# One cast of a whole weight unit on ScalarE in place of two casts of its halves

## The chip, the core and the metric

The kernel runs on one core of a Trainium2 chip. The metric is the device time of one execution in microseconds (us); lower is better. Four compute engines matter here, each with its own program and its own queue, in order: TensorE (PE in the profile, its weight loads PEld), VectorE (DVE), ScalarE (ACT) and GpSimd (POOL). SyncE (SP) issues nearly all DMA transfers. The engines meet only at semaphores: an instruction waits until a counter has reached a value, and another raises it when it ends.

## What is computed

The reference runs two transformer-like stacks of two layers each over 256 tokens of width 1024. The first stack has four kinds of attention and a gated feed-forward block, the second two feed-forward blocks around a mixer of a short convolution and trailing means. All the weight goes into matrix products with the 256 rows of activations. Cut to its frame:

```python
for l in range(DEPTH):                       # first stack, DEPTH = 2
    z = rmsnorm(x, g_pre_mix[l]) @ w_in[l]   # then four attentions -> mix
    x = x + rmsnorm(mix @ w_out[l], g_post_mix[l])
    h = rmsnorm(x, g_pre_ffn[l])
    x = x + rmsnorm((silu(h @ w_gate[l]) * (h @ w_up[l])) @ w_down[l], g_post_ffn[l])
for l in range(DEPTH):                       # second stack
    x = x + 0.5 * rms_norm(swiglu(rms_norm(x, ffn1_pre[l]), gate_up1, down1), ffn1_post[l])
    x = x + rms_norm(hybrid_mixer(rms_norm(x, mix_pre[l]), ...), mix_post[l])
    x = x + 0.5 * rms_norm(swiglu(rms_norm(x, ffn2_pre[l]), gate_up2, down2), ffn2_post[l])
```

The weights are float32. The kernel writes each factor as a high part (`fp32r`, fewer bits) and a low part (what the high part leaves out), and makes each product of three matmuls: high by high, low by high, high by low.

## The kernel before

**Weight units.** The weights of the whole program are cut into 304 units of up to 128 x 2048 numbers (1 MB), numbered `g` = 0, 1, 2, ... in the order in which TensorE uses them. A unit takes this way:

1. SyncE loads it into one of R = 3 buffers `raw` (L776). The load of unit g waits until the low part of unit g - 3 is complete.
2. ScalarE copies it into one of W = 4 buffers `whi` as the high part (`cast`, L1078). It waits for the load and until TensorE has done with unit g - 4 for both token tiles.
3. VectorE subtracts and writes the low part into `wlo` (`low_part`, L1596).
4. TensorE multiplies, for token tile 0 first (`step(0, k)`) and two units later for tile 1 (`step(1, k - 2)`).

Of each unit there are two halves of 1024 columns. ScalarE casts them in two operations: `hi_a(g)` holds the waits and the first half, `hi_b(g)` the second. Each raises `hi_done` by 1. VectorE's `lo(g, e)` waits for `hi_done` to reach 2g + e + 1, makes the low part of half e, and raises `split_done` by 1. TensorE waits for `hi_done` (`high_ready`) and for `split_done` (`split_ready`) half by half. Six units have another shape: four of the latents (2 x 712 columns) and two of the up projections (512 columns, and 768 on 96 rows).

**Order.** Nothing is scheduled by a tool: each engine's program is written out. `refill(freed)` calls `hi_a` and `hi_b` of unit `freed + 4` in a row. At three kinds of places other ScalarE work stands between the two halves: at the start (`hi_a(3)`, the eviction and squares of the latents of tile 0, `hi_b(3)`), and twice in `boundary`, which ends each of the ten stages: `hi_a(last - 1 + W)`, the squares of tile 1's result (`square_y`, L1126), `hi_b` of the same unit; then `square_x` (L1151), `hi_a(last + W)`, the turned activations of tile 1 (L1143, L1134), `hi_b`.

**VectorE around a boundary.** In order: the low parts of the unit before the last refill, `scaled` of tile 0 (L1624 twice), `residual` (L1640 twice), in most stages a block transposition of half of x (`turn_x`, L1647), `gained` (L1657), the low part of the last piece of the feed-forward block for tile 1 (`f_low`, L1741, raises `flo`), then `turned_lo` (L1668, L1664, raises `alo`), and the same for tile 1. TensorE turns x through the array (L2401) between its last `down` steps (L2386 to L2388), waits for `flo` ahead of the last `down` step but one of tile 1, and for `alo` ahead of the next stage.

**Names in the rows.** L1279 and L1282 are the eviction and the squares of the latents, L1826 their scaling on VectorE, L1914 the eviction of turned keys, L2628 the scores, L2438 a matmul of a 256-column unit, L2418 one of a 512-column unit, L2885 the first matmul of the pool groups of the second mixer.

Of the kernel before, what the change touches and what calls it, by code (L numbers as in the profile page):

```python
# [15 lines left out]
P = 128  # L16
# [28 lines left out]
LAT0, MQ0, MV, DQ0, UPS, DV, FQ0, FV = 0, 2, 4, 5, 7, 8, 9, 11  # L45
# [8 lines left out]
def base1(l):  # L54
    return U1 * l
# [6 lines left out]
def mixer2(l):  # L62
    return base2(l) + IN_2


def used(g):

    return g + 1 - sum(1 for l in range(LAYERS) if mixer2(l) + PG <= g)
# [145 lines left out]
def build(nc, A, held, held_piece, held_qk, held_x, held_p, out):  # L214
    with ExitStack() as ctx:
# [3 lines left out]
        def sem(name):  # L219
            return ctx.enter_context(nc.semaphore(name))  # L220
# [173 lines left out]
        hi_done, split_done = sem("hi_done"), sem("split_done")  # L394
# [677 lines left out]
        def _(act):  # L1072
# [1 line left out]
            act.dma_start(posi[:, :], A["positions"].rearrange("a (t p) -> p (a t)", p=P),  # L1074
                          allow_slow_non_contiguous=True).then_inc(pos_loaded, 16)

            def cast(g, c0, n, rows=P):
                return nc.scalar.activation(whi[g % W][0:rows, c0:c0 + n], raw[g % R][0:rows, c0:c0 + n], ACT.Copy  # L1078
                                            ).then_inc(hi_done, 1)

            def hi_a(g):
                if g == 0:
                    act.wait_ge(first_loaded, 16)
                else:
                    act.wait_ge(loaded[g % R], 32 * (g // R + 1) - (16 if g % R == 0 else 0))
                if g >= W:
                    freed = g - W
                    l = [l for l in range(LAYERS) if mixer2(l) + PG == freed]
                    if l:
                        act.wait_ge(pg_done, 4 * l[0] + 4)  # L1090
                    else:
                        act.wait_ge(done[1], used(freed))
                l = [l for l in range(LAYERS) if g in (base1(l) + LAT0, base1(l) + LAT0 + 1, base1(l) + UPS)]
                if not l:
                    cast(g, 0, 1024)
                elif g == base1(l[0]) + UPS:
                    cast(g, 0, 512)
                else:
                    cast(g, 0, 2 * LAT)

            def hi_b(g):
                if g == 0:
                    act.wait_ge(loaded[0], 16)
                l = [l for l in range(LAYERS) if g in (base1(l) + LAT0, base1(l) + LAT0 + 1, base1(l) + UPS)]
                if not l:
                    cast(g, 1024, 1024)
                elif g == base1(l[0]) + UPS:
                    cast(g, 512, 768, QRH)
                else:
                    cast(g, 2 * LAT, 2 * LAT)  # L1110

            def refill(freed):
                g = freed + W
                if g <= LAST:
                    hi_a(g)
                    hi_b(g)
# [37 lines left out]
            def boundary(s, last, after_squares, after_refill, first_eviction):  # L1154
# [8 lines left out]
                if s + 1 < STAGES:  # L1163
                    if s not in BY_CHUNK:
                        turned_hi(0, 0, s + 1)
                    if s + 1 not in MOVED_X:
                        turned_hi(0, 1, s + 1)
                    hi_a(last - 1 + W)
                square_y(1, 0, s, last)
                square_y(1, 1, s, last)  # L1170
                if s + 1 < STAGES:
                    hi_b(last - 1 + W)
                    square_x(0, s + 1)
                    if last + W <= LAST:
                        hi_a(last + W)
                    if s in BY_CHUNK:
                        turned_hi(1, 0, s + 1)
                    if s + 1 in MOVED_X:
                        moved_gained(0, s + 1)
                    if s not in BY_CHUNK:  # L1180
                        turned_hi(1, 0, s + 1)
                    if last + W <= LAST:
                        hi_b(last + W)
                    turned_hi(1 if s + 1 not in MOVED_X else 0, 1, s + 1)
                    first_eviction()
                    square_x(1, s + 1)
# [1787 lines left out]
```

## Time and profile before

| | |
|---|---|
| median of three runs | 1730.62 us (1729.38 to 1731.65) |
| the profiled execution, its own time | 1730.42 us |
| its span in the trace | 1728.7 us, so 1.7 us lie around it |
| TensorE busy | 1719.3 us |
| VectorE busy | 1234.5 us |
| ScalarE busy | 925.4 us |
| ScalarE's casts (L1078), 608 | 607.5 us, 1045 ns each |
| VectorE's low parts (L1596), 608 | 717.3 us, 1216 ns each |
| granted TensorE clock | 0.999 of full speed |

A row of the profile names the line, the engine, the operation and what it writes and reads. Busy time is the sum over an engine's operations; the idle time ahead of an operation is told with what ended it. Matmuls are pipelined: each is shown with 389 ns, while the next of its size starts 227 ns after it when nothing holds it (12 in 2.72 us in the chain of waits). So a gap of TensorE of up to 0.16 us is not seen as idle time, and must be read from the starts.

### The profile page before, as it was taken

How to read it: one execution, taken by the hardware profiler on the slowest of the kernel's cores; microseconds unless marked ns; L12 is line 12 of the kernel's file. 1: busy time of each engine (PE TensorE's matmuls, PEld its weight loads, DVE VectorE, ACT ScalarE, POOL GpSimd, SP SyncE). 2: the span in 40 equal slices, each digit the busy share in tenths (PEclk: the TensorE clock that was granted, in tenths of full speed). 3: DMA queues.
4: the chain of work that ended last, by engine and by line, in shares of the span. 5: the costliest groups of instructions: out<-in, count | busy, mean ns of one | idle time of the engine just before them, and what ended most of it. 6: DMA issues, size and time to landing. Idle time of an engine off the chain costs nothing.

```text
span 1728.7 us, 22123 instructions
## 1 busy us (share of the span) xinstructions
PE 1719.3 (99%) x8069; PEld 1427.0 (83%) x8069; DVE 1234.5 (71%) x1583; ACT 925.4 (54%) x1436; POOL 119.9 (7%) x263
## 2 busy tenths in 40 slices
PE   9999999999999999999999999999999999999998
PEld 7888888888888888888888888888888888888887
DVE  8986656998655766666986866676656797686665
ACT  6765445767444554455564554455445556455443
POOL 6300000321000100000000000000000100000000
PEclk9999999999999999999999999999999999999999
DMA  8658775666777678768676687768786777668773
GB/s 272 207 188 255 230 233 189 205 225 212 230 237 228 214 241 255 235 206 275 225 255 206 218 252 231 228 210 250 241 255 209 267 227 252 210 218 249 231 221 121
DMA packets 352924, 393.89 MB, mean 228 GB/s; under 512 B 90576, under 2 KB 281584, under 8 KB 352560
## 3 DMA queue, kind: packets, MB, share of 16 engines
q1 hardware_dynamic: 350336, 384.73, 70.9%
q0 software_dynamic: 2176, 7.75, 1.4%
q8 instruction: 64, 1.05, 0.3%
q14 instruction: 44, 0.36, 0.1%
q10 hardware_dynamic: 304, 0.01, 0.0%
HBM read 358.34 MB, written 34.08 MB: 227 GB/s over the span
## 4 chain that ended last, share of the span: by engine, by line
PE 93%; DVE 2%; DMA 2%; ACT 1%; SPq 0%; issue 0%; POOL 0%; DVEq 0%; POOLq 0%; ACTq 0%
PE Dp L2418 26%; PE Gp L2418 19%; PE Tp L2418 19%; PE Dp L2386 8%; PE Dp L2388 8%; PE Dp L2387 8%; PE Dp L2438 2%; DVE wlo L1596 1%; DMA held_piece<-inner 1%; PE Gp L2628 1%; DMA stage<-held_piece 1%; ACT whi L1078 0%; DMA raw<-in_w_in 0%; PE Tp L2401 0%; PE Dp L2659 0%
## 5 line engine op out<-in xcount | busy, mean ns | idle before, releaser
L1596 DVE TENSOR_TENSOR wlo<-raw,whi 128x1024 fp32r<-128x1024 f32 (+1 forms) x608 | 717.3, 1216 | 259.5 <-ACT whi L1078 258.9
L1078 ACT ACTIVATE whi<-raw 128x1024 fp32r<-128x1024 f32 (+1 forms) x608 | 607.5, 1045 | 347.4 <-PE Dp L2418 94.5
L2418 PE MATMUL Dp<-whi,a_hi 128*128 128x512 f32 (+1 forms) x668 | 179.0, 389 | 0.6 <-DVE a_lo L1668 0.4
L2418 PE MATMUL Dp<-whi,a_lo 128*128 128x512 f32 (+1 forms) x668 | 178.9, 388 | 0.0
L2418 PE MATMUL Dp<-wlo,a_hi 128*128 128x512 f32 (+1 forms) x668 | 176.9, 387 | 0.0
L2418 PEld LDWEIGHTS Dp<-wlo,a_hi 128*128 128x128 f32 x668 | 124.9, 188 | 25.2
L2418 PEld LDWEIGHTS Dp<-whi,a_hi 128*128 128x128 f32 x668 | 123.2, 188 | 26.7 <-DVE a_lo L1668 1.5
L2418 PEld LDWEIGHTS Dp<-whi,a_lo 128*128 128x128 f32 x668 | 124.3, 188 | 24.6
L2386 PE MATMUL Dp<-whi,b_hi 128*128 128x512 f32 (+1 forms) x364 | 144.5, 397 | 0.0
L2388 PE MATMUL Dp<-whi,b_lo 128*128 128x512 f32 (+1 forms) x364 | 141.5, 389 | 0.0
L2387 PE MATMUL Dp<-wlo,b_hi 128*128 128x512 f32 (+1 forms) x364 | 141.4, 389 | 0.0
L2418 PE MATMUL Gp<-whi,a_lo 128*128 128x512 f32 x480 | 129.8, 390 | 0.0
L2418 PE MATMUL Gp<-wlo,a_hi 128*128 128x512 f32 x480 | 128.4, 389 | 0.0
L2418 PE MATMUL Tp<-whi,a_hi 128*128 128x512 f32 x480 | 128.4, 389 | 0.0
L2418 PE MATMUL Gp<-whi,a_hi 128*128 128x512 f32 x480 | 128.3, 389 | 0.0
L2418 PE MATMUL Tp<-whi,a_lo 128*128 128x512 f32 x480 | 128.3, 389 | 0.0
L2418 PE MATMUL Tp<-wlo,a_hi 128*128 128x512 f32 x480 | 128.3, 389 | 0.0
L2418 PEld LDWEIGHTS Gp<-wlo,a_hi 128*128 128x128 f32 x480 | 90.1, 188 | 18.8
L2418 PEld LDWEIGHTS Tp<-whi,a_hi 128*128 128x128 f32 x480 | 90.1, 188 | 18.8
L2418 PEld LDWEIGHTS Tp<-whi,a_lo 128*128 128x128 f32 x480 | 90.1, 188 | 18.8
L2418 PEld LDWEIGHTS Gp<-whi,a_hi 128*128 128x128 f32 x480 | 90.1, 188 | 18.7
L2418 PEld LDWEIGHTS Tp<-wlo,a_hi 128*128 128x128 f32 x480 | 90.1, 188 | 18.7
(298 smaller groups left out, 2224.2 us busy)
## 6 DMA issues: line engine op xcount, KB each, us to landing
raw<-in_ffn_w_gate_up SPq DMA_DIRECT2D x176, 512.0 KB, 5.0
raw<-in_w_in SPq DMA_DIRECT2D x132, 512.0 KB, 4.9
raw<-in_ffn_w_down SPq DMA_DIRECT2D x88, 512.0 KB, 4.5
raw<-in_w_gate SPq DMA_DIRECT2D x44, 512.0 KB, 4.0
raw<-in_w_up SPq DMA_DIRECT2D x44, 512.0 KB, 5.1
raw<-in_w_down SPq DMA_DIRECT2D x44, 512.0 KB, 4.5
held<-Z SPq DMA_DIRECT2D x132, 128.0 KB, 4.4
Z<-held SPq DMA_DIRECT2D x132, 128.0 KB, 4.8
```

The costliest lines, as they stand in the source:

```text
L1078: return nc.scalar.activation(whi[g % W][0:rows, c0:c0 + n], raw[g % R][0:rows, c0:c0 + n], ACT.Copy).then_inc(hi_done, 1)
L1596: return V.tensor_tensor(wlo[g % W][0:rows, c0:c0 + n], raw[g % R][0:rows, c0:c0 + n], whi[g % W][0:rows, c0:c0 + n].bitcast(F32), ALU.sub ...
L2386: mm(o, hi, wh, start=start, stop=False, skip_group_check=True)
L2387: mm(o, hi, wl, start=False, stop=False, skip_group_check=True)
L2388: return mm(o, lo, wh, start=False, stop=stop, skip_group_check=True)
L2418: return mm(bank, a[:, 4 * h + k, tile(t)], w[g % W][:, n * k:n * k + n], start=start, stop=stop, skip_group_check=True)
L2438: return mm(bank, a[:, k, tile(t)], w[g % W][:, 256 * k:256 * k + 256], start=start, stop=stop, skip_group_check=True)
L2628: ins = mm(o, score_q(n, h), score_k(n, h), start=True, stop=True)
```

## The change

`cast` gets an argument `halves`, by which it raises `hi_done`. For the 298 units of the common shape `hi_a` casts all 2048 columns in one operation and raises `hi_done` by 2, and `hi_b` does nothing. The six units of another shape stay as they are. VectorE's low parts stay in halves; since `hi_done` now rises by 2 at the end of the whole cast, the low part of the first half waits for the whole, as does TensorE's first use of the high part. Where work stood between the halves, it now stands behind the whole.

```diff
-            def cast(g, c0, n, rows=P):
+            def cast(g, c0, n, rows=P, halves=1):
                 return nc.scalar.activation(whi[g % W][0:rows, c0:c0 + n], raw[g % R][0:rows, c0:c0 + n], ACT.Copy
-                                            ).then_inc(hi_done, 1)
+                                            ).then_inc(hi_done, halves)
...
                 if not l:
-                    cast(g, 0, 1024)
+                    cast(g, 0, 2048, halves=2)
                 elif g == base1(l[0]) + UPS:
                     cast(g, 0, 512)
...
                 if not l:
-                    cast(g, 1024, 1024)
-                elif g == base1(l[0]) + UPS:
+                    return
+                if g == base1(l[0]) + UPS:
                     cast(g, 512, 768, QRH)
```

The order on TensorE, VectorE, GpSimd and SyncE is the same in both kernels. On ScalarE it moves at the places named above. At the start, on ScalarE, with the cast of unit 3 (`whi3<-raw0`) and the latents of tile 0 (L1279, L1282), before:

```order
L1078 ACTIVATE whi3<-raw0 128x1024
L1279 ACTIVATE Z<-Dp,st 128x356
L1282 ACTIVATE inner,st<-Z 128x192
L1282 ACTIVATE inner,st<-Z 128x128
L1078 ACTIVATE whi3<-raw0 128x1024
L1262 ACTIVATE sinh<-Z 128x64
```

and now:

```order
L1151 ACTIVATE Z,st<-x 128x1024
L1078 ACTIVATE whi3<-raw0 128x2048
L1279 ACTIVATE Z<-Dp,st 128x356
L1282 ACTIVATE inner,st<-Z 128x192
L1282 ACTIVATE inner,st<-Z 128x128
L1262 ACTIVATE sinh<-Z 128x64
```

The latents now stand behind the second half's work too, and the second half ahead of them.

On ScalarE at the end of the feed-forward block of the first stack's second layer (the turned activations L1143 of tile 0, the squares L1126 of tile 1, then the next stage), before:

```order
L1143 ACTIVATE a_hi<-stage 128x4x128
L1078 ACTIVATE whi0<-raw1 128x1024
L1126 ACTIVATE Z,st<-Dp 128x512 x2
L1078 ACTIVATE whi0<-raw1 128x1024
L1151 ACTIVATE Z,st<-x 128x1024
L1078 ACTIVATE whi1<-raw2 128x1024
L1134 ACTIVATE stage<-stage,prm 128x4x32 x4
L1143 ACTIVATE a_hi<-stage 128x4x128
```

and now:

```order
L1143 ACTIVATE a_hi<-stage 128x4x128
L1078 ACTIVATE whi0<-raw1 128x2048
L1126 ACTIVATE Z,st<-Dp 128x512 x2
L1151 ACTIVATE Z,st<-x 128x1024
L1078 ACTIVATE whi1<-raw2 128x2048
L1134 ACTIVATE stage<-stage,prm 128x4x32 x4
L1143 ACTIVATE a_hi<-stage 128x4x128
```

The squares of tile 1 stand behind a whole cast, and `square_x` (L1151) is one half cast nearer to them.

## Rows read from the trace of the kernel before

**Rows 1.** The page: engines' busy time with count, then the chain's shares.

```profile
PE 1719.3 (99%) x8069; PEld 1427.0 (83%) x8069; DVE 1234.5 (71%) x1583; ACT 925.4 (54%) x1436; POOL 119.9 (7%) x263
PE 93%; DVE 2%; DMA 2%; ACT 1%; SPq 0%; issue 0%; POOL 0%; DVEq 0%; POOLq 0%; ACTq 0%
```

**Rows 2.** Groups by form: count | busy us, mean ns | idle us before, releaser.

```profile
L1078 ACT ACTIVATE whi<-raw 128x1024 fp32r<-128x1024 f32 x596 | 598.8, 1051 | 341.4 <-PE Dp L2418 94.5 <-PE Tp L2418 91.0 <-PE Dp L2388 78.4
L1078 ACT ACTIVATE whi<-raw 128x512 fp32r<-128x512 f32 x2 | 1.2, 616 | 0.0
...
L1596 DVE TENSOR_TENSOR wlo<-raw,whi 128x1024 fp32r<-128x1024 f32 x596 | 706.9, 1223 | 257.9 <-ACT whi L1078 257.3
```

**Rows 3.** Timeline of one unit in a feed-forward block: start us, us, instruction, [idle].

```profile
604.11 2.01 ACT L1078 ACTIVATE whi<-raw 128x1024 fp32r<-128x1024 f32 x2 [2.10 <-PE Dp L2418]
...
605.21 2.36 DVE L1596 TENSOR_TENSOR wlo<-raw,whi 128x1024 fp32r<-128x1024 f32 x2 [1.76 <-ACT whi L1078]
...
609.29 1.07 PE L2418 MATMUL Gp<-whi,a_hi 128*128 128x512 f32 x4
...
611.11 1.07 PE L2418 MATMUL Gp<-wlo,a_hi 128*128 128x512 f32 x4
```

**Rows 4.** Timeline of the first 31 us, the latents of tile 0.

```profile
18.02 1.04 ACT L1078 ACTIVATE whi<-raw 128x1024 fp32r<-128x1024 f32 x1
...
18.97 0.54 ACT L1279 ACTIVATE Z<-Dp,st 128x356 f32<-128x356 f32 x1
...
20.60 1.42 PE L2418 MATMUL Dp<-whi,a_hi 128*128 128x512 f32 x4
...
23.20 0.68 DVE L1826 SCALAR_TENSOR_TENSOR Z<-Z,st,gp 128x192 f32<-128x192 f32 x2 [0.70 <-POOL st L980]
...
27.12 2.35 DVE L1596 TENSOR_TENSOR wlo<-raw,whi 128x1024 fp32r<-128x1024 f32 x2
...
29.11 1.15 PE L2438 MATMUL Dp<-wlo,a_hi 128*128 128x256 f32 x8
...
29.66 0.42 DVE L1914 COPY Z<-Tp 128x256 f32<-128x256 f32 x1
...
30.22 0.34 PE L2628 MATMUL Dp<-Z 64*128 64x128 f32 x1
```

**Rows 5.** Timeline of the boundary at 590 us, VectorE and TensorE.

```profile
582.57 2.36 DVE L1596 TENSOR_TENSOR wlo<-raw,whi 128x1024 fp32r<-128x1024 f32 x2 [0.52 <-ACT whi L1078]
584.85 1.28 DVE L1624 TENSOR_TENSOR Z<-Dp,gp 128x512 f32<-128x512 f32 x2
...
587.49 1.14 DVE L1647 STREAM_TRANSPOSE Z<-x 128x512 f32<-128x512 f32 x1
...
589.11 0.43 DVE L1741 TENSOR_TENSOR b_lo<-Z,b_hi 128x256 fp32r<-128x256 f32 x1
...
589.59 0.50 PE L2386 MATMUL Dp<-whi,b_hi 128*128 128x512 f32 x1
```

**Rows 6.** Timeline of the boundary at 770 us, VectorE and TensorE.

```profile
766.75 1.41 DVE L1640 SCALAR_TENSOR_TENSOR x<-Z,st,x 128x512 f32<-128x512 f32 x2
...
768.85 0.60 PE L2401 MATMUL Gp<-ident,x 128*128 128x128 f32 x4
```

**Rows 7.** Timeline in the second mixer, layer 0 and then layer 1.

```profile
820.97 2.36 DVE L1596 TENSOR_TENSOR wlo<-raw,whi 128x1024 fp32r<-128x1024 f32 x2 [2.66 <-ACT whi L1078]
...
834.85 0.39 PE L2885 MATMUL Tp<-b_hi,whi 128*128 128x256 f32 x1 [0.33 <-DVE wlo L1596]
...
1398.05 2.35 DVE L1596 TENSOR_TENSOR wlo<-raw,whi 128x1024 fp32r<-128x1024 f32 x2
...
1400.24 0.28 PE L2885 MATMUL Tp<-b_hi,whi 128*128 128x256 f32 x1
```

**Rows 8.** Timeline of the boundary at 1550 us, tile 1.

```profile
1550.57 0.69 DVE L1668 TENSOR_TENSOR a_lo<-stage,a_hi 128x512 fp32r<-128x512 f32 x1
...
1551.62 0.62 PE L2418 MATMUL Dp<-whi,a_hi 128*128 128x512 f32 x2
```

## The prediction

> **What bounds the kernel now.** I read the page first, then the groups by form, then the timelines around the places where TensorE's starts are further apart than its work explains. TensorE is busy 99% of the span and has 93% of the chain that ended last; ScalarE is busy 54% and has 1% of the chain [rows 1]. So nothing can be won by less ScalarE work as such. It can matter only where TensorE waits, directly or through VectorE, for something that comes out of ScalarE. The profile's median is close to the runs': the profiled execution took 1730.42 us, 0.2 less than their median of 1730.62, and I count from 1730.42. A measurement of this kernel can tell about 0.2% from no change, that is 3.5 us, so "slower" begins at 1734.1.
>
> **What one cast costs, before and after.** Two halves in a row take 2.01 us together [rows 3]: one takes 1.05 us [rows 2], and the second starts a little before the first has ended. A cast of 512 columns takes 0.616 us and one of 1024 takes 1.051 [rows 2], so 512 more columns cost 0.435 us. No row shows 2048 columns; from these two it is 1.051 + 2 x 0.435 = 1.92 us. The bounds are 1.85 us, if the fixed part is all that a second half shares (2.01 less the 0.16 that 0.616 leaves over after 0.435, rounded), and 2.01 us, if nothing is saved. I take 1.92. So ScalarE is free 0.09 us earlier per unit, and the first half of the high part is out 1.92 - 1.05 = 0.87 us later. 298 units (596 halves, rows 2) give 27 us less ScalarE time, all of it off the path.
>
> The Trainium skill, page "ScalarE: Activation LUTs", section "What ACT_TABLE_LOAD costs", gives 186 ns + 0.833 ns per column for such an operation, with neighbours overlapping by some 93 ns. The estimate from it is 1.89 us for 2048 columns, 0.03 less than mine; the row for 1024 agrees within 0.02 us. It would make each term below 0.03 us smaller.
>
> **The wait that is added.** VectorE's low part of the first half waits for the whole cast, so it starts 0.87 us later wherever VectorE had been waiting for the cast; the second half's low part follows it, since VectorE needs 1.22 us for each [rows 2]. In all VectorE waited 257.3 us for casts [rows 2], nearly all in the feed-forward blocks and part of the second mixer. What is queued behind that wait is VectorE's next work in order, and behind the second low part the reload of the `raw` buffer on SyncE, with the stores and fetches that stand behind that load.
>
> **In the run of a feed-forward block** this is covered. In [rows 3] the casts run from 604.11 to 606.12, the low parts from 605.21 to 607.57. TensorE takes the high part at 609.29 and the low part at 611.11. After the change the high part is out at 606.03 and the low parts at 608.44: still 3.3 us and (first half, out at 607.3) 3.8 us ahead. The cover is TensorE's work on the two units in between. There are some 250 such units and I price them at nothing. The reload starts 0.87 us later of a turn of three units; if that cover were gone it would show as ScalarE waiting for a load.
>
> **At the start** (one place). The whole cast of unit 3 stands ahead of the latents' eviction, which had begun at 18.97 behind the half cast of 18.02 [rows 4]; it starts 0.87 us later. The latents' norm goes over GpSimd to VectorE's L1826 at 23.20, before which VectorE was idle 0.70 us for GpSimd [rows 4]: it goes to 24.07. From there VectorE has work without a gap up to the low parts of unit 4, 27.12 to 29.47, and L1914, 29.66 to 30.08 [rows 4]. TensorE began to use those low parts at 29.11, the second half four matmuls later, and the scores began at 30.22, 0.14 after L1914 [rows 4]. Both now come 0.87 us later, against about 0.1 us of slack: +0.8 us. Against it stands that TensorE's four matmuls at 20.60 took 1.42 us in place of 1.07 since they waited for the second half of unit 3, which now comes before 20; but TensorE then only waits longer for the scores. So this gain is worth nothing: the wait that was late next takes it.
>
> **At the ends of feed-forward blocks.** In [rows 5] VectorE waits 0.52 us for a cast, does both low parts up to 584.93, starts L1624 at 584.85 and then has one thing after another (L1640, L1647, L1657, L1741) up to 589.54. TensorE starts the next `down` step at 589.59, so it waits for that L1741. All of it shifts by 0.87 us and so does TensorE. The same chain, with the x half turned on VectorE (L1647), stands at 1155 us. Two places: +1.74 us. At 770 us and at 1336 us x is turned on TensorE alone. There VectorE's second L1640 ends at 768.16 and TensorE's second turn starts at 768.85 [rows 6], 0.69 us of cover against 0.87: +0.2 us, of which half is lost again in the short wait for L1741 that follows. Two places: +0.2 us. At 299 us the unit in question is one of the latents, which stay in halves: nothing.
>
> **In the second mixer.** At 820.97 VectorE waits for a cast and then works without a gap until the low part of the pool groups' unit; TensorE waits for that at 834.85 [rows 7]. +0.87 us in layer 0. In layer 1 the same first low part ends at 1398.05 + 1.22 = 1399.27 and TensorE wants it at 1400.24 [rows 7]: 0.97 us of cover, just enough. What sets the start of the chain at 820.97 is a fetch over DMA, so this term may be there or not in another run: it is 0 or 0.87.
>
> **Where ScalarE itself ends a wait of TensorE** behind a pair of casts it is 0.09 us sooner. I count two such places, the last output part of the attention in each layer: -0.2 us. Taking the second halves away from between L1134, L1143 and L1140 at the boundaries makes those earlier by a half cast, but TensorE does not wait for them: nothing.
>
> **Sum.** 0.8 + 1.74 + 0.2 + 0.87 - 0.2 = +3.4 us: 1730.42 + 3.4 = 1733.8 us. With the bounds of the cast (0.80 to 0.96 in place of 0.87) and the mixer's term in or out it is +2.4 to +3.8, or 1732.8 to 1734.2.
>
> The Trainium skill, page "Perfetto Trace Analysis", section "Optimizing Scalar/DVE Operations", has rules both ways: larger operations help if the engine is saturated, and where ScalarE or VectorE is not saturated but causes bubbles elsewhere, breaking instructions up may let work be completed sooner. The 54% of ScalarE [rows 1] puts this case under the second one, which speaks against the change and for the sign of my sum.
>
> **Rivals.** (1) Hidden: the waits at 590, 1155 and 835 us are ended by something that does not follow the low parts, and only the start or a part of it stays: 0 to +1.3 us, 1730.4 to 1731.7. For it: the waits are short, 0.33 us at most as shown [rows 7]. Against it: in [rows 5] no operation of VectorE has idle time ahead of it after the low parts.
> (2) Slower on tile 1's path: the squares of tile 1 (L1126) now stand behind a whole cast at each of the nine inner boundaries. If the full 0.87 us goes through to L1668, which ends at 1551.26 while TensorE wants it at 1551.62 [rows 8], the stall is 0.87 - 0.36 = 0.51 us, and at nine boundaries 4.6 us: 1733.8 + 4.6 = 1738.4. It decides from 0.36 us on. I expect only some 0.2 to 0.3 us to go through, since the second square waits for TensorE anyway and VectorE waits for the second.
> (3) Gain: ScalarE has 1% of the chain, 17 us [rows 1]; its casts get 4.5% shorter (0.09 of 2.01), so 0.8 us at most: 1729.6. More than that has no row.
> (4) The change does not do what it says, for instance the count is raised in two steps of which the first comes early: then the time stays, 1730.4.
>
> **How the numbers follow.** The sum holds with 0.60, and since it lies just below the bound of 1734.1, 0.36 of that is within 0.2% and 0.24 above. Rival 1 has 0.16, rival 2 has 0.17 (slower), in full or in part; rival 3 and unseen gains 0.05, of which 0.03 are beyond 0.2%; rival 4 0.02. Faster 0.03; same 0.36 + 0.16 + 0.02 + 0.02 = 0.56; slower 0.24 + 0.17 = 0.41. The likeliest's own range is 1732.8 to 1734.8. The range for 8 in 10 leaves out the lower end of rival 1 and the upper part of rival 2: 1731.2 to 1736.2.
>
> **What would show it.** In the profile after: one form of the cast of 2048 columns, 298 times, near 1.92 us (off by 0.1 and every term moves by that); VectorE's idle time for casts up from 257 us by about 0.87 us for each unit where it waits; L1826 near 24.1 and the scores near 31.0 us; the `down` step behind L1741 held by some 0.9 us at two boundaries; TensorE's busy time almost unchanged in the blocks between. Seen stage by stage, the lost time should lie in the first 31 us, at the two boundaries with L1647 and at the pool groups, and nowhere in the runs of the blocks. It is wrong if TensorE waits within the blocks, if tile 1's L1668 holds it at several boundaries, or if the start loses nothing.

## The result

| | before | after |
|---|---|---|
| median | 1730.82 us (four runs) | 1747.15 us (four runs, 1742.49 to 1749.02) |
| ratio, with its 95% interval | | 1.0093 (1.0081 to 1.0105) |
| the profiled execution | 1730.42 us, span 1728.7 us | 1748.40 us, span 1746.6 us |

The change costs 16.3 us, almost five times the 3.4 us that I had forecast, and the time lies 11 us above my range. The page of the changed kernel, its engines and then its chain that ended last, and the two groups by form (count, busy us, mean ns, idle us before and releaser), the counterparts of [rows 1] and [rows 2]:

```profile
PE 1725.3 (99%) x8069; PEld 1425.6 (82%) x8069; DVE 1240.5 (71%) x1583; ACT 895.2 (51%) x1138; POOL 128.4 (7%) x263
PE 65%; DMA 13%; DVE 10%; ACT 5%; issue 4%; SPq 2%; POOL 1%; DVEq 0%; ACTq 0%; POOLq 0%
```

```profile
L1078 ACT ACTIVATE whi<-raw 128x2048 fp32r<-128x2048 f32 x298 | 569.5, 1912 | 328.7 <-PE Dp L2418 91.2 <-PE Tp L2418 83.6 <-PE Gp L2418 80.4
...
L1596 DVE TENSOR_TENSOR wlo<-raw,whi 128x1024 fp32r<-128x1024 f32 x596 | 709.3, 1227 | 318.2 <-ACT whi L1078 317.8
```

The whole cast takes 1.912 us (I had taken 1.92), and ScalarE is busy 30 us less. What the busy times don't say stands in the chain: TensorE had 93% of it, and now has 65%, with DMA at 13%, VectorE at 10% and ScalarE at 5%. DMA was in none of the terms of my sum.

Both programs give TensorE the same 8069 matmuls in the same order. So I took, for each, its start after less its start before, both from the span's start; what that lag grows by in a stage is the stage's loss. "Forecast" is my sum laid out by stage, and the last column, for later, the same from the trace of the kernel called both_ahead_whole below.

| stage, in times of before | forecast, us | after | both_ahead_whole |
|---|---|---|---|
| first 31 us | +0.8 | +0.35 | -0.30 |
| rest of mixing 1, layer 0, to 120 | -0.1 | +0.49 | -0.09 |
| feed-forward, to 299 | 0 | +0.55 | +0.15 |
| mixing 1, layer 1, to 410 | -0.1 | +0.04 | -0.04 |
| feed-forward, to 591 | +0.87 | +1.87 | +0.82 |
| feed-forward, to 772 | +0.1 | +2.18 | +0.17 |
| mixer, to 983 | +0.87 | +1.79 | +1.35 |
| feed-forward, to 1158 | +0.87 | +7.03 | +1.03 |
| feed-forward, to 1340 | +0.1 | +0.41 | +0.23 |
| mixer, to 1549 | 0 | +2.34 | +1.32 |
| feed-forward, to the end | 0 | +0.93 | +0.58 |
| sum | +3.4 | +17.98 | +5.22 |

Thirteen of the 18 us lie in feed-forward blocks, and only about 2 of these at the blocks' ends, where I had looked. The rest is a few large stalls in the middle of blocks, where I had priced 250 units at nothing. TensorE in the changed kernel, timeline (start us, us, instruction, [idle before, releaser]):

```profile
674.41 0.47 PE L2386 MATMUL Dp<-whi,b_hi 128*128 128x512 f32 x1 [1.81 <-DVE wlo L1596]
...
1020.04 0.47 PE L2386 MATMUL Dp<-whi,f_hi 128*128 128x512 f32 x1 [1.38 <-DVE wlo L1596]
...
1066.16 0.47 PE L2386 MATMUL Dp<-whi,b_hi 128*128 128x512 f32 x1 [2.02 <-DVE wlo L1596]
```

TensorE waits for a low part there, 6.4 us in five such waits at L2386 over the whole program. My prediction had left the low part of a unit's first half 3.8 us ahead of TensorE, and the high part 3.3 us. All its waits of this kind (us in total, times, longest):

```profile
PE Dp L2386 <- DVE wlo L1596: 6.4, 5, 2.0
```

**What runs round.** The rows below are from the chain that ended last in the changed kernel, between 639 and 674 us (start us, us, what):

```profile
640.30 0.33 SPq L776
...
641.21 0.38 SPq L608
...
641.69 5.70 DMA Z<-held
647.41 0.04 ACT b_hi L1208
...
647.73 1.91 ACT whi L1078
...
653.09 5.13 DMA Z<-held
...
659.33 1.81 ACT whi L1078
661.17 2.37 DVE wlo L1596 x2
...
664.59 0.45 SPq L608
...
671.20 1.81 ACT whi L1078
673.04 1.24 DVE wlo L1596
...
674.41 0.47 PE Dp L2386
```

Each feed-forward block turns its products (the "pieces", 256 columns each) through DRAM: SyncE stores a piece (L601) and fetches it turned (L608), ScalarE makes its high part at L1208. On SyncE the fetch stands behind the load of a weight unit (L776), which waits for the second low part of the unit three back. On ScalarE the next cast stands behind L1208. So there is a ring: cast, low parts, load, fetch, L1208, cast of the unit two further on. The same lap in the timeline of the kernel before, and then two laps of the changed one:

```profile
642.19 2.01 ACT L1078 ACTIVATE whi<-raw 128x1024 fp32r<-128x1024 f32 x2
643.29 2.36 DVE L1596 TENSOR_TENSOR wlo<-raw,whi 128x1024 fp32r<-128x1024 f32 x2 [0.68 <-ACT whi L1078]
645.68 0.93 SPq L776 DMA_DIRECT2D raw<-in_ffn_w_gate_up  x2
646.71 1.00 SPq L608 DMA_DIRECT2D Z<-held  x2
...
651.91 0.42 ACT L1208 ACTIVATE b_hi<-Z 128x256 fp32r<-128x256 f32 x1 [1.90 <-DMA Z<-held]
...
653.07 2.01 ACT L1078 ACTIVATE whi<-raw 128x1024 fp32r<-128x1024 f32 x2
```

```profile
647.73 1.90 ACT L1078 ACTIVATE whi<-raw 128x2048 fp32r<-128x2048 f32 x1
...
649.67 2.36 DVE L1596 TENSOR_TENSOR wlo<-raw,whi 128x1024 fp32r<-128x1024 f32 x2 [1.38 <-ACT whi L1078]
...
652.05 0.94 SPq L776 DMA_DIRECT2D raw<-in_ffn_w_gate_up  x2
...
653.09 1.00 SPq L608 DMA_DIRECT2D Z<-held  x2
...
658.24 0.42 ACT L1208 ACTIVATE b_hi<-Z 128x256 fp32r<-128x256 f32 x1 [5.03 <-DMA Z<-held]
...
659.23 1.91 ACT L1078 ACTIVATE whi<-raw 128x2048 fp32r<-128x2048 f32 x1
...
670.42 0.42 ACT L1208 ACTIVATE b_hi<-Z 128x256 fp32r<-128x256 f32 x1 [6.67 <-DMA Z<-held]
...
671.10 1.90 ACT L1078 ACTIVATE whi<-raw 128x2048 fp32r<-128x2048 f32 x1
```

Link by link, from the starts:

| | before | after |
|---|---|---|
| cast to its first low part | 1.10 us | 1.94 us |
| low parts to the load | 2.39 | 2.38 |
| load to the fetch | 1.03 | 1.04 |
| fetch to L1208 (the transfer) | 5.20 | 5.15 |
| L1208 to the cast two units on | 1.16 | 0.99 |
| one lap | 10.88 | 11.50, the next 11.87 |

TensorE needs 24 matmuls of 227 ns for a unit, 5.45 us, so 10.9 us for two. A lap of the kernel before takes just that: ScalarE got there with nearly nothing to spare, and no stall of TensorE says so. The change makes the first link 0.84 us longer, and the laps shown 0.62 and 0.99 us longer as a whole, so each of them falls behind TensorE by 0.6 to 1.0 us. One sees it in what the whole cast is ahead of TensorE's first use of it, for every second unit of this block (before, then after): 2.37 and 1.91 us at the unit cast at 635.98, then 3.17 and 1.04, then 3.17 and 0.42, then 2.07 and 1.40, of which the last only because TensorE had waited 2 us. Later in a block the pieces come every three units, 16.3 us, and the lap loses nothing: from 676 us on the cast is 2.9 to 3.2 us ahead again, to the end of the block.

So my forecast's theory (the added wait costs only where its 0.87 us reach TensorE at once) has a rival, which I call A: the delay comes round, and grows until it reaches TensorE. Beside it stood B: not the wait costs but the size of the operation, since whatever ScalarE has to do stands behind 1.9 us in place of 1.05.

### The profile page after: what moved, and what is told of

The parts are those of the page before. It is cut to its first block, busy times and chain, and to the rows that moved or that the text cites. A ratio compares the mean times of both kernels' runs of the same rounds, so it can differ in the third digit from the quotient of the medians.

```text
span 1746.6 us, 21827 instructions
## 1 busy us (share of the span) xinstructions
PE 1725.3 (99%) x8069; PEld 1425.6 (82%) x8069; DVE 1240.5 (71%) x1583; ACT 895.2 (51%) x1138; POOL 128.4 (7%) x263
## 3 DMA queue, kind: packets, MB, share of 16 engines
q8 instruction: 64, 1.05, 0.3%
## 4 chain that ended last, share of the span: by engine, by line
PE 65%; DMA 13%; DVE 10%; ACT 5%; issue 4%; SPq 2%; POOL 1%; DVEq 0%; ACTq 0%; POOLq 0%
PE Dp L2418 15%; PE Tp L2418 14%; PE Gp L2418 13%; PE Dp L2386 6%; PE Dp L2387 6%; PE Dp L2388 6%; DVE wlo L1596 6%; DMA Z<-held 5%; ACT whi L1078 4%; DMA held_x<-Z 2%; DMA stage<-held_piece 2%; SPq L776 1%; PE Dp L2438 1%; DMA held_piece<-inner 1%; DMA held_piece<-dil_masks 1%
## 5 line engine op out<-in xcount | busy, mean ns | idle before, releaser
L1078 ACT ACTIVATE whi<-raw 128x2048 fp32r<-128x2048 f32 (+2 forms) x310 | 578.3, 1868 | 334.8 <-PE Dp L2418 91.2
L2386 PE MATMUL Dp<-whi,b_hi 128*128 128x512 f32 (+1 forms) x364 | 145.6, 400 | 6.4 <-DVE wlo L1596 5.0
```

The costliest lines, as they stand in the source:

```text
L2386: mm(o, hi, wh, start=start, stop=False, skip_group_check=True)
```

## Experiments

Twelve kernels. Ratios are to the kernel before, run in turn on the same chip.

**The wait alone.** Casts as before, in halves:

```diff
             def lo(g, e):
-                dve.wait_ge(hi_done, 2 * g + e + 1)
+                dve.wait_ge(hi_done, 2 * g + 2)
```

> The kernel before, with its casts in halves, but VectorE's low part of the first half waits for both halves (hi_done reaches 2g + 2). So the wait is there and the larger operation is not. Theory A (a loop): a later low part makes the load on SyncE later, and with it the store and fetch of the feed-forward block's products queued behind that load; ScalarE waits for the fetch at L1208 with the next cast behind it, so the delay comes round and grows until TensorE waits for a low part. Then nearly the whole loss is here too: 1744 to 1752 us, with TensorE stalls of over 0.9 us near 489, 669, 1012 and 1055 us of the kernel before. Theory B (the larger operation: other ScalarE work stands behind a whole cast): 1730 to 1734 us.

1755.46 us, ratio 1.0146 (1.0130 to 1.0161). This is 3 us above what I had expected for theory A and far above the range of B. B is out: without any larger operation the loss is all there, and even 8 us larger than with the whole cast. The stalls that I had named came at two of the four places (the lag grows by 2.5 us at 669 us of before and by 1.1 at 1055, by 0.6 at 489 and by nothing at 1012), and others stand at 1235 and 1619 us: which lap reaches TensorE changes from kernel to kernel, and the feed-forward blocks lose 13.6 us together, where they lose 13.0 in the changed kernel. The 8 us are explained in part. This edit also catches unit 0, a unit of another shape whose second half is loaded later: TensorE's first use of its low part moves from 7.22 to 9.69 us, and the first 31 us lose 2.8 us (3.2 in a second kernel with the same wait, below). And two halves end 2.01 us after their start, not 1.91, so each lap is longer still. But the trace is of the shortest of the four runs, 1751.54 us, and loses 3.1 us more than that of the changed kernel; what the other runs (1753.68 to 1757.31 us) lose beyond it no trace shows. Their mean granted clock was 0.996 to 0.998, that of the profiled run 0.999.

**Where the whole casts are.** Two complements: `hi_a` casts 2048 columns for the units of feed-forward blocks only, or for all others only.

```diff
+            def whole(g):
+                return any(0 <= g - ffn_base(F) < NFFN for F in range(3 * LAYERS))
...
-                if not l:
+                if not l and whole(g):
                     cast(g, 0, 2048, halves=2)
+                elif not l:
+                    cast(g, 0, 1024)
```

> Whole casts only for the units of the feed-forward blocks, halves in the attention and mixer stages. Theory A: the feed-forward stages keep what the trace of the changed kernel shows (11 to 13 us in all), the mixers lose little: 1740 to 1744 us. My prediction's theory (only the boundaries count): about 1733 us.

> The complement: whole casts in the attention and mixer stages only. Theory A: the second mixer keeps its 1.8 and 2.3 us, the start its 0.4, the feed-forward blocks nothing: 1734 to 1736 us. If the mixers' loss comes in from the feed-forward block ahead of them it is 1731 to 1732 us.

1742.76 us (ratio 1.0073, 1.0058 to 1.0088) and 1734.05 us (1.0026, 1.0016 to 1.0036). The losses are 13.1 and 4.4 us, together 17.6, about the 16.3 of the whole change. By stage, whole_outside_ffn loses 1.02 and 1.74 us in the mixers and between -0.05 and +0.17 us in each feed-forward block, so the mixers make their own loss.

**The places of my sum undone.** The changed kernel, with halves again for units 0 to 4, the first unit behind each feed-forward block, and units 4 to 12 of the mixer.

```diff
+            def whole(g):
+                return not (g <= 4 or any(g == ffn_base(F) + NFFN for F in range(3 * LAYERS))
+                            or any(4 <= g - mixer2(l) <= 12 for l in range(LAYERS)))
```

> The changed kernel with halves again at the places that my sum named: units 0 to 4, the first unit behind each feed-forward block, and units 4 to 12 of the second mixer. If these places carry the loss: 1730 to 1732 us. Theory A: only their own part goes (start 0.4, boundaries 2, mixers 4), the loss within the blocks stays: 1739 to 1743 us.

1741.28 us, ratio 1.0062 (1.0047 to 1.0077). Against the kernel before it loses 11.1 us, so my places are worth 5 to 6 us of the 16.3; the stalls in the middle of the blocks stay (+1.85 us at 669 us of before, +1.86 at 1055, +2.76 at 1619).

**Half the dose.** The first cast takes 1536 columns and the second 512, so the first low part waits 0.43 us longer in place of 0.87.

```diff
                 if not l:
-                    cast(g, 0, 1024)
+                    cast(g, 0, 1536)
...
-                    cast(g, 1024, 1024)
+                    cast(g, 1536, 512)
```

> Casts of 1536 and 512 columns in place of 1024 and 1024: the first low part waits 0.43 us more in place of 0.87. If delays were only added up place by place as in my prediction, the loss would be about half: 1738 us. Theory A has slack to use up first (3.1 to 4.1 us per unit, lap by lap), so clearly less than half: 1731 to 1735 us, without stalls of over 0.5 us within the blocks.

1732.55 us, ratio 1.0010 (1.0001 to 1.0020): half of the wait costs 2.4 us, the whole of it 16.3. In the same block of the trace the laps take 11.16 and 11.14 us, from 642.81 over 653.97 to 665.11: each falls behind by a quarter of a us. After four such laps that would be 1.1 us of the 3 us of cover, and then the pieces come further apart: TensorE never feels it, and the feed-forward block to 772 us loses 0.00 us. Of the 2.1 us that this trace loses, 0.4 lie at each of the two boundaries with L1647, as half of my 0.87 says, and 1.5 at the pool groups of layer 1.

**The ring cut on SyncE.** The changed kernel; each fetch stands ahead of the wait and the load of the unit behind which it stood.

```diff
             def put(g, parts):
+                ahead(g)      # the fetches that were in behind(g)
                 if g >= R:
                     sp.wait_ge(split_done, 2 * (g - R) + 2)
```

> The changed kernel, but on SyncE the fetches of the feed-forward products (L608, both token tiles) stand ahead of the wait and the load of the unit behind which they stood; the stores stay. Theory A: the loop is cut, since the fetch no longer waits for a low part, so the stalls within the feed-forward blocks go: 1732 to 1738 us (the mixers' 4 us stay). Theory B: nothing changes on ScalarE, 1744 to 1750 us. If SyncE, which now waits for the stores to land ahead of the load, makes the loads late instead, over 1750 us, with ScalarE's casts waiting for DMA.

1747.71 us, ratio 1.0099 (1.0074 to 1.0124), no gain. Taken alone, this time speaks against A. The trace says what happened. The stalls in the middle of the blocks are gone, as A has it (at 489, 669, 1012 and 1055 us of before the lag does not grow at all), but SyncE now waits 426.5 us for the stores to land, with the loads behind it (22.6 us in the kernel before), and TensorE waits where it turns x. SyncE's and TensorE's waits in this kernel (us in total, times, longest):

```profile
SPq L608 <- DMA held<-Z: 426.5, 96, 7.0
```

```profile
PE Tp L2408 <- DVE x L1647: 5.1, 6, 1.2
```

The cut traded one delay for another, so its time settles nothing.

**The ring cut on ScalarE.** The changed kernel; in a feed-forward block the cast stands ahead of L1208 of pieces 0 to 8. In the trace of the kernel before TensorE uses these pieces 4 to 29 us after their low part is ready, so they can wait.

```diff
                     ffn_step(1, F, k - 2, g0)
                     refill(g0 + k - 2)
+                    ffn_high(0, F, k, g0)       # f_hi_out, taken out of ffn_step
+                    ffn_high(1, F, k - 2, g0)
```

> The changed kernel, but on ScalarE within each feed-forward block the cast (refill) stands ahead of L1208, the high part of pieces 0 to 8, which waits for the fetch; in the changed kernel it stands behind. The loop of theory A is cut at another link, SyncE untouched. The pieces have 4 to 27 us of slack against TensorE, so moving them back by a cast costs nothing. Theory A: within the blocks TensorE no longer waits; what is left is the start, the boundaries and the mixers: 1734 to 1738 us. Theory B (the size of the operation): 1744 to 1750 us.

> The same order of ScalarE with the casts in halves as before. The kernel before has hardly any stalls within the blocks, so theory A gives 1729.0 to 1730.5 us, the same within 0.1% of it; if the longer way of the pieces costs, over 1731 us.

1748.28 us (ratio 1.0103, 1.0088 to 1.0118) with whole casts, and 1744.39 us (1.0081, 1.0064 to 1.0098) with halves: not only was nothing won, the kernel with halves lost 14 us. Waits in cast_ahead_whole:

```profile
DVE f_lo L1746 <- ACT f_hi L1208: 126.6, 48, 3.7
...
DVE b_lo L1746 <- ACT b_hi L1208: 125.6, 48, 4.5
```

VectorE makes each piece's low part (L1741, here L1746) ahead of the unit's low parts. With L1208 behind a cast, VectorE waits for it 96 times, 2.6 us each, with the low parts behind. I had moved the wait from one queue to the next. So the cut has to be made on both.

**The ring cut on ScalarE and VectorE.**

```diff
                     ffn_step(1, F, k - 2)
                     refill(g0 + k - 2)
+                    ffn_low(0, F, k)            # f_low, taken out of ffn_step
+                    ffn_low(1, F, k - 2)
```

> As cast_ahead_whole, and VectorE gets the same order: within the feed-forward blocks the low parts of the unit stand ahead of L1741 of pieces 0 to 8, which waits for L1208. In cast_ahead_whole VectorE waited 126 us for f_hi and 126 us for b_hi at L1741 with the low parts behind it, so the loop had only moved to VectorE. Theory A: with both queues reordered neither a cast nor a low part stands behind the fetch, and the stalls within the blocks go: 1734 to 1738 us. Theory B (the size of the operation, whatever the order): 1744 to 1750 us.

> The same two orders with the casts in halves. Theory A: nothing left to gain within the blocks but the 1 to 2 us of short stalls that the kernel before has there: 1728.5 to 1730.5 us. If the pieces' longer way, two engines later, makes the round over the DMA queue late: 1732 to 1745 us as in cast_ahead_halves.

1737.18 us (ratio 1.0041, 1.0028 to 1.0055), as expected of A. Each against the kernel before that ran beside it, 7.0 us are lost in place of 16.3, so some 9 us are gone (10.0 by the medians themselves), with the casts as large as in the changed kernel and the low part waiting as long. By stage, the feed-forward blocks lose 3.0 us in place of 13.0. In the trace of both_ahead_whole the casts of the block now run at TensorE's pace, and L1208 has no idle time:

```profile
642.82 1.92 ACT L1078 ACTIVATE whi<-raw 128x2048 fp32r<-128x2048 f32 x1 [3.52 <-PE Dp L2398]
644.64 0.40 ACT L1208 ACTIVATE f_hi<-Z 128x256 fp32r<-128x256 f32 x1
...
653.70 1.92 ACT L1078 ACTIVATE whi<-raw 128x2048 fp32r<-128x2048 f32 x1 [2.27 <-PE Dp L2398]
...
659.14 1.92 ACT L1078 ACTIVATE whi<-raw 128x2048 fp32r<-128x2048 f32 x1 [2.91 <-PE Tp L2428]
```

Over the whole program ScalarE waits at L1208 for a fetch 76.8 us in the kernel before, 0.8 us in both_ahead_whole, and in the changed kernel (us in total, times, longest):

```profile
ACT b_hi L1208 <- DMA Z<-held: 82.1, 19, 6.9
ACT f_hi L1208 <- DMA Z<-held: 46.4, 14, 6.2
```

VectorE's wait for casts, of the changed kernel and then of both_ahead_whole:

```profile
DVE wlo L1596 <- ACT whi L1078: 319.5, 198, 4.9
```

```profile
DVE wlo L1601 <- ACT whi L1078: 343.2, 211, 4.1
```

The kernel that is 10 us faster has 24 us more of this wait. That is the idle time that costs nothing: VectorE waits because ScalarE waits for TensorE.

The kernel with halves and this order takes 1729.99 us, ratio 1.0001 (0.9992 to 1.0010): the reordering by itself does nothing, since the kernel before has no loss in the ring to give back. No version beat both kernels.

**Both parts taken away, and the wait alone outside the ring.** The two orders of both_ahead_whole with the undone places of undo_local, and the two orders with the one-line edit of wait_only.

> As both_ahead_whole, and in halves again the units of undo_local: 0 to 4, the first behind each feed-forward block, 4 to 12 of the second mixer; 264 or so units keep the whole cast. If the loss has these two parts and no third (the loop within the blocks 10 us, the places of my sum 5 to 7 us), nothing is left: 1729.5 to 1731.5 us. If whole casts cost by themselves anywhere else, over 1732 us.

> The two reordered queues, casts in halves, both low parts waiting for both halves. wait_only lost 8 us more than the changed kernel, whose casts are 0.1 us shorter than two halves. If that 0.1 us only mattered because the loop passed it on lap by lap, it now costs little: 1736 to 1740 us, against 1737.2 of both_ahead_whole. If it costs at each place by itself, 1743 us or more.

1732.01 us, ratio 1.0010 (1.0000 to 1.0019): the two parts carry nearly all; 2.1 us remain, half a us above the range that I had given for "nothing is left". In the trace 1.4 of them are one wait, for the low part of the pool groups' unit in layer 1:

```profile
1401.38 0.39 PE L2903 MATMUL Tp<-b_hi,whi 128*128 128x256 f32 x1 [1.17 <-DVE wlo L1609]
```

It is there although the units just ahead of it are in halves. VectorE's chain to it starts behind a fetch (of the mixer's turned pieces), and in the kernel before it runs earlier against TensorE in layer 1 than in layer 0 ([rows 7] show the two margins). In eight of the twelve kernels, and in the changed one, the lag grows there by 1.3 to 1.5 us; in two by 0.7 to 0.8, and in undo_local, with the same casts there as this kernel, and in both_ahead_halves not at all. So it isn't the casts there that decide. When that fetch lands may be it, but I have not tested this.

1742.11 us, ratio 1.0065 (1.0050 to 1.0080), above the expected 1736 to 1740, and 4.9 us over both_ahead_whole. Of the difference of 6.8 us between the two traces 3.5 lie in the first 31 us (unit 0, as above) and 2.4 in the mixers. The feed-forward blocks lose 0.9 us more. So where the ring is cut, the 0.1 us per cast costs little; in the mixers, where nothing was cut, it seems to cost still, though what a mixer loses also changes between kernels with the same casts there, as said above.

## Why the prediction was wrong

**The cost of a cast** was right (1.92 against 1.912 us), and with it the 0.87 us. The Trainium skill's formula (page "ScalarE: Activation LUTs", section "What ACT_TABLE_LOAD costs"), 1.89 us, is 0.02 us off.

**"In the run of a feed-forward block this is covered"** is the step that failed. I followed the delay forward to TensorE, found 3.3 us of cover, and put all 250 units at nothing. I did name the reload on SyncE and "the stores and fetches that stand behind that load", and then asked only whether the load would come late for ScalarE. It didn't. The fetch did. The row that would have told stands in the trace of before, shown above: ScalarE idle for `Z<-held` ahead of L1208 by 1.90 us, with a cast behind it. Once ScalarE waits for something that its own earlier cast releases, a cover can't be read off one unit. Measured: 9 to 10 us, shown by reordering both queues (16.3 us lost, then 7.0) with the wait left in place.

**Ends of feed-forward blocks**: right. I said +0.87 twice; the lag grows by 0.75 at 590 us and 0.72 at 1155, and TensorE waits for the low part of the last piece as forecast:

```profile
592.91 0.50 PE L2386 MATMUL Dp<-whi,b_hi 128*128 128x512 f32 x1 [0.64 <-DVE b_lo L1741]
```

**At 770 and 1336 us**: right. TensorE's second turn comes 0.25 and 0.22 us later (I had 0.2), and 0.11 and 0.08 are left behind the wait for L1741 (I had 0.1).

**The gain of 0.2 us** at the last output part of the attention: right. The lag falls by 0.08 us at 117 us of before and by 0.11 at 409.

**The second mixer**: the mechanism was right, the size too small. In layer 0 TensorE's wait ahead of the pool groups grew by the 0.87 us of my sum, but 4.7 us earlier a second wait had appeared in the same chain, for the low part of the unit before, which I had not looked at: before, it ended 1.06 us ahead of TensorE. In layer 1 I had "just enough" cover, 0.97 us; the start of the chain came later as well, and nothing of it held. Layer 0 in the changed kernel:

```profile
837.44 0.73 PE L2418 MATMUL Dp<-wlo,a_hi 128*128 128x512 f32 x2 [0.41 <-DVE wlo L1596]
...
842.11 0.39 PE L2885 MATMUL Tp<-b_hi,whi 128*128 128x256 f32 x1 [1.20 <-DVE wlo L1596]
```

+1.8 and +2.3 us in place of +0.87 and 0.

**The start**: half right. The latents' eviction came 0.94 us later, as I had said; L1826 only 0.35, and the scores 0.35:

```profile
19.91 0.54 ACT L1279 ACTIVATE Z<-Dp,st 128x356 f32<-128x356 f32 x1
...
23.55 0.68 DVE L1826 SCALAR_TENSOR_TENSOR Z<-Z,st,gp 128x192 f32<-128x192 f32 x2 [0.69 <-POOL st L980]
...
30.57 0.34 PE L2628 MATMUL Dp<-Z 64*128 64x128 f32 x1
```

In between stands GpSimd's first operation of the latents' norm, which took 1.06 us before and takes 0.49 now; it swallowed 0.6 us. I had read that stretch only from its two ends.

**The rivals.** Each was one step long: hidden at once, or late at once, and none was a ring. Tile 1's path (rival 2) is there, at one place with 0.43 us of the 0.51 that I had priced and at three others with 0.1 to 0.2 us, under 1 us in all in place of 4.6; the first of them, where before TensorE had not waited visibly:

```profile
130.43 1.21 PE L2418 MATMUL Dp<-whi,a_hi 128*128 128x512 f32 x4 [0.55 <-DVE a_lo L1668]
```

My rule from the Trainium skill (page "Perfetto Trace Analysis", section "Optimizing Scalar/DVE Operations": where an engine is not saturated but makes bubbles elsewhere, break instructions up) pointed the right way, and the trace agrees with its sign: at 54% busy, the larger operation cost 0.9%. It names no size.

**Sum.** Without the ring the forecast of +3.4 us stands against +5.2 us in the trace of both_ahead_whole and 7.0 between the medians. So the sum was too small by a third to a half even for its own places, and my range ended a us too low for them. That it is no further off is partly luck: in that trace the start gains 0.3 us where I had a loss of 0.8, and the mixer of layer 1 loses 1.3 where I had nothing. One slip of mine changes nothing: 0.616 less 0.435 leaves 0.18 us, not 0.16, so the lower bound of the cast should have been 1.83.

## What to carry to other kernels

Before a wait is called covered, follow its delay past the consumer: what does the delayed instruction release, on which queue does that stand, and does it come back to the engine on which it began? Where it does, add up one lap and set it against the time in which the bottleneck does the same amount of work; here a lap of 10.88 us stood against 10.9, so 0.43 us more per unit cost nothing in the middle of the blocks (2.4 us in all) and 0.87 cost 16.3 in all, and the cover of 3 us only said after how many laps the delay would show. And before a ring is cut by reordering one queue, ask which queue will hold the same wait next: with ScalarE alone reordered the time stayed at 1748 us, since VectorE then waited for L1208 ahead of the low parts; with both it fell to 1737.

## What I had not expected of the hardware

After some waits of TensorE of 2 us and more, and not after others, its granted clock fell to the lower of its two levels. The stretch around 1066 us of the changed kernel, by 4 us (busy times, then PEclk, DMA share, GB/s), and TensorE's rows in it:

```profile
1062.00:1066.00 4.00, 2.14 (x10) 1.45 (x8) 2.70 (x5) 3.82 (x6) 0.00 (x0) 1.00 0.61 195
1066.00:1070.00 4.00, 3.83 (x11) 3.02 (x12) 3.97 (x7) 1.23 (x1) 0.00 (x0) 0.61 0.41 109
1070.00:1074.00 4.00, 4.00 (x19) 3.30 (x18) 0.81 (x1) 0.41 (x1) 0.00 (x0) 0.96 1.04 339
```

```profile
1067.40 0.63 PE L2387 MATMUL Dp<-wlo,b_hi 128*128 128x512 f32 x1
1067.83 0.63 PE L2388 MATMUL Dp<-whi,b_lo 128*128 128x512 f32 x1
```

The starts are 0.43 us apart in place of 0.227, half speed (1.2 in place of 2.4 GHz), for nine matmuls, 1.8 us in all: the wait of 2.02 us cost nearly twice itself. In whole_in_ffn the same follows a wait of 2.10 us, with +2.35 us for the wait and +1.47 right behind it. In the two kernels in which both low parts wait for both halves it follows the wait for unit 0's low part (2.20 and 2.62 us), and is a part of what they lose in the first 31 us. The length of the wait does not decide it alone: besides the wait of 1.81 us at 674 us, those of 2.09 and 2.23 us in wait_only brought nothing, nor did the longest of the feed-forward blocks, in undo_local:

```profile
1631.30 0.47 PE L2394 MATMUL Dp<-whi,b_hi 128*128 128x512 f32 x1 [2.51 <-DVE wlo L1604]
```

From the second matmul on the starts are 0.23 us apart, and the granted clock at 1.00. So the size of a stall is not its price; what decides between them no run here shows. The runs of the changed kernel differ by up to 6.5 us where those of the kernel before differ by 2.3. That such falls come in some runs and not in others would fit: in the three runs of wait_only that were not profiled the mean granted clock was 0.996 to 0.998, in every run of the kernel before 0.999 or more. For the changed kernel it was 0.999 or 1.000 in each run, which is too coarse to tell.
